# One-column activations around the norms of an eight-core macaron decoder block

## The chip, the cores and the metric

The kernel runs on one Trainium2 chip, on 8 cores that work independently, each on its own 2048 tokens. The time is the device time of the slowest core in microseconds (us).

## The reference

One decoder layer on `x` of shape (2, 8192, 1024), float32:

```python
x = x + 0.5 * swiglu(rmsnorm(x, ffn1_norm), ...)           # 1024 -> 2816 -> 1024
h = rmsnorm(x, mix_norm)
glu_a, glu_b, q, k, v, g_conv, g_attn = split(h @ w_in)
conv_out = silu(layernorm(causal_depthwise_conv(glu_a * sigmoid(glu_b)))) @ w_proj
attn_out = sliding_window_attention_with_sinks(rope(q), rope(k), v) @ w_o
x = x + (sigmoid(g_conv + b1) * conv_out + sigmoid(g_attn + b2) * attn_out) @ w_out
x = x + 0.5 * swiglu(rmsnorm(x, ffn2_norm), ...)
out = rmsnorm(x, final_norm)
```

`rmsnorm` divides by the root of the mean square over the 1024 channels; `layernorm` also takes the mean away.

## The kernel before

Each core holds its tokens with channels on the partitions, in four tiles of 512 tokens (t = 0 to 3) and a halo of 128 tokens (t = H). Two streams of steps are written out by hand: `ffn_stream` (both feed-forward networks) and `mixer_stream` (projection, convolution, attention, output). `schedule()` merges them into one list with a table of costs, and every engine's program walks through this one list, so the order on every engine is fixed. Engines wait for each other by semaphores only. `Plan` hands out the PSUM banks (four of them, `MAIN`, for the feed-forward steps), the temporary tiles `tm` and the slots for weight blocks.

ScalarE's program, `act_program`, is the one that matters here. It calculates the reciprocal roots as exp(-0.5 * ln(mean + eps)), all sigmoids by Tanh, and the softmax by Exp. There are four kinds of RMS norm: n1 ahead of the first feed-forward network (tiles 0 to 3 and halo), n2 ahead of the mixer (the same five), n3 ahead of the second network (four) and n4 at the end (four), 18 in all. A norm goes like this: ScalarE squares (L832 or L852), GpSimd adds the squares (L1156) or not, TensorE sums over channels by a matmul with ones (L687, L694), ScalarE takes Ln (L858) and Exp (L860), and VectorE scales the tile in eight steps (L988, or L994 for n4). The convolution's LayerNorm (step `lns`, one per tile) does the same with a Square at L930, a VectorE step at L1106 for the variance, Ln at L932 and Exp at L934. The FFN's steps (`gu`) are two groups of eight matmuls at L676, a Tanh at L866, and two VectorE steps at L999 and L1002 which free the two PSUM banks. Softmax exponentials are at L925, the gates' Tanh at L948, the LayerNorm's affine and Tanh at L939 and L942, the rotary tables' Sin at L882 and L883.

ScalarE holds the tables of one set of functions at a time. Nothing in the code loads them: the compiler puts a table load (`ACT_TABLE_LOAD` in the profile, with the line of the activation behind it) ahead of an activation whose function the set at hand lacks. The first activation of all, at L835, is a Square on a constant.

Of the kernel before, what the change touches and what calls it, by code (L numbers as in the profile page):

```python
# [7 lines left out]
AF = mybir.ActivationFunctionType  # L8
# [400 lines left out]
def build_nc():  # L409
# [20 lines left out]
    with ExitStack() as es:  # L430
        def sb(name, shape, dtype):
            return es.enter_context(nc.sbuf_tensor(name, shape, dtype))
# [45 lines left out]
        hcols = sb("hcols_sb", [128, 9, 8], F32)  # L478
        misc = sb("misc_sb", [128, 32], F32)
        sink8 = sb("sink8_sb", [128, 16], F32)  # L480
        sflat = S[:].rearrange("p a b c -> p (a b c)")
        Xh = sflat[:, 0:1024].rearrange("p (a b) -> p a b", a=8)
        cos_h, sin_h = sflat[:, 1024:1152], sflat[:, 1152:1280]
# [52 lines left out]
        fill = sem("fill")  # L536
        sqp = sem("sqp")
        warm = sem("warm")
        rt = sem("rt")
        xnk = sem("xnk")  # L540
        outk = sem("outk")
# [276 lines left out]
        def act_program(act):  # L818
            f_ = act.e.activation

            def fill_tile(*name):
# [3 lines left out]
                    act.wait_ge(*tile_free(before))  # L825
                return tile(*name)

            def square(src, N, first, name, ready):

                act.wait_ge(*ready)  # L830
                out = first if first is not None else fill_tile("sq", *name)
                f_(out=out[:, 0:N], in_=src, func=AF.Square).then_inc(sq.h, sq.mark(*name))  # L832
# [6 lines left out]
            for st in steps:  # L839
# [13 lines left out]
                elif kind in ("n1", "n2", "n3", "n4"):  # L853
                    N, p = width(t), bank(kind, t)
                    act.wait_ge(k_misc, k_misc.of(0))
                    act.wait_ge(mm, mm.of(kind, t))
                    out = fill_tile("n1", t) if kind == "n1" else acc_of(ACC[kind], t)
                    f_(out=out[:, 0:N], in_=p[:, 0:N], func=AF.Ln, scale=1.0 / D, bias=misc[:, 2:3]).then_inc(rt.h, rt.mark("ln", kind, t))  # L858
                    act.wait_ge(rt, rt.of("ln", kind, t))
                    f_(out=out[:, 0:N], in_=out[:, 0:N], func=AF.Exp, scale=-0.5).then_inc(rt.h, rt.mark("exp", kind, t))  # L860
                elif kind == "gu":
                    f, t, b = st[1:]
                    N = width(t)
                    act.wait_ge(mm, mm.of("g", f, t, b))
                    out = fill_tile("gu", f, t, b)
                    f_(out=out[:, 0:N], in_=bank("g", f, t, b)[:, 0:N], func=AF.Tanh, scale=0.5).then_inc(th.h, th.mark(f, t, b))  # L866
                elif kind == "dn":
                    f, t, dc = st[1:]
                    N = width(t)
                    if dc == 0 and t != H and ffn_before(f, t, 2):  # L870
                        g, x = ffn_before(f, t, 2)
                        act.wait_ge(*((outk, outk.of(x, 7)) if g else (xnk, xnk.of("n2", x, 7))))
                    square(x_of(t)[:, dc, 0:N], N, acc_of(f, t) if dc == 0 else None, ("dn", f, t, dc), (xk, xk.of("dn", f, t, dc)))
                elif kind == "wo":
                    t, dc = st[1:]
                    if dc == 0:
                        act.wait_ge(*((xnk, xnk.of("n3", t - 1, 7)) if t else (warm, warm.of(0))))
                    square(x_of(t)[:, dc, :], NT, accM[:] if dc == 0 else None, ("wo", t, dc), (xk, xk.of("wo", t, dc)))
                elif kind == "taba":
                    N = width(t)  # L880
                    act.wait_ge(tb, tb.of(t, 8))
                    f_(out=sin_of(t)[:, 0:N], in_=sin_of(t)[:, 0:N], func=AF.Sin, scale=misc[:, 1:2]).then_inc(ts.h, ts.mark("sin", t))  # L882
                    f_(out=cos_of(t)[:, 0:N], in_=cos_of(t)[:, 0:N], func=AF.Sin, scale=-1.0, bias=misc[:, 4:5]).then_inc(ts.h, ts.mark("cos", t))  # L883
                elif kind == "kv":
                    N = width(t)
                    for gp in range(2):
                        act.wait_ge(mm, mm.of("k", t, gp))
                        before = plan.qb.before["k", t, gp]
                        if before is not None:
                            act.wait_ge(mm, mm.of(before[0] + "r", *before[1:]))  # L890
                        f_(out=qb[:, plan.qb.slot["k", t, gp], 0:N], in_=bank("k", t, gp)[:, 0:N], func=AF.Copy).then_inc(qc_.h, qc_.mark("k", t, gp))
                    for bl in range(N // 128):
                        act.wait_ge(mm, mm.of("v", t, bl))
                        s = 0 if t == H else 1 + bl
                        if s == 4 and t:
                            act.wait_ge(ck, ck.of("v", t))
                        f_(out=V[:, s, :], in_=bank("v", t, bl)[:, 0:256], func=AF.Copy).then_inc(vk.h, vk.mark(t, bl))
                elif kind == "q":
                    t, qc = st[1:]
                    act.wait_ge(mm, mm.of("q", t, qc))  # L900
                    before = plan.qb.before["q", t, qc]
                    if before is not None:
                        act.wait_ge(mm, mm.of(before[0] + "r", *before[1:]))
                    f_(out=qb[:, plan.qb.slot["q", t, qc], :], in_=bank("q", t, qc)[:, :], func=AF.Copy).then_inc(qc_.h, qc_.mark("q", t, qc))
                elif kind == "glu":
                    t, cc = st[1:]
                    N = width(t)
                    act.wait_ge(mm, mm.of("gb", t, cc))
                    out = fill_tile("glu", t, cc)
                    f_(out=out[:, 0:N], in_=bank("gb", t, cc)[:, 0:N], func=AF.Tanh, scale=0.5).then_inc(gt.h, gt.mark(t, cc))  # L910
                elif kind == "conv":
                    t, cc = st[1:]
                    act.wait_ge(cv, cv.of(t, cc))
                    out = lnB[:] if cc == 0 else fill_tile("sq", "conv", t, cc)
                    if cc == 0 and t:
                        act.wait_ge(ly, ly.of("scale", t - 1, 7))
                    f_(out=out, in_=cvo[:, cc, :], func=AF.Square).then_inc(csq.h, csq.mark(t, cc))
                elif kind == "at":
                    t, k = st[1:]
                    w = t * UNITS + k  # L920
                    if 1 <= k <= UNITS:
                        u = w - 1
                        act.wait_ge(nx, nx.of(u))
                        for h in range(4):
                            f_(out=S[:, u % 3, h, 0:129], in_=S[:, u % 3, h, 0:129], func=AF.Exp, scale=0.125, bias=sm[:, u % 4, 1, h:h + 1],  # L925
                               accum_out=sm[:, u % 4, 2, h:h + 1]).then_inc(ex.h, ex.mark(u, h))
                elif kind == "lns":
                    act.wait_ge(mm, mm.of("p1", t))
                    out = fill_tile("lns", t)
                    f_(out=out, in_=bank("p1", t)[:, :], func=AF.Square, scale=1.0 / D).then_inc(lm.h, lm.mark(t))  # L930
                    act.wait_ge(lv, lv.of(t))
                    f_(out=out, in_=out, func=AF.Ln, bias=misc[:, 3:4]).then_inc(lr.h, lr.mark("ln", t))  # L932
                    act.wait_ge(lr, lr.of("ln", t))
                    f_(out=lnB[:], in_=out, func=AF.Exp, scale=-0.5).then_inc(lr.h, lr.mark("exp", t))  # L934
                elif kind == "lna" and 1 <= st[2] <= 8:
                    t, cc = st[1], st[2] - 1
                    y = cvo[:, cc, :]
                    act.wait_ge(lz, lz.of(t, cc))
                    f_(out=y, in_=y, func=AF.Identity, scale=hcols[:, C_LNG, cc:cc + 1], bias=hcols[:, C_LNB, cc:cc + 1]).then_inc(lt.h, lt.mark("affine", t, cc))  # L939
                    out = fill_tile("lna", t, cc)  # L940
                    act.wait_ge(lt, lt.of("affine", t, cc))
                    f_(out=out, in_=y, func=AF.Tanh).then_inc(lt.h, lt.mark("tanh", t, cc))  # L942
                elif kind == "gin":
                    t, dc = st[1:]
                    for x, y, col in (("pgc", "gc", C_GBC), ("pga", "ga", C_GBA)):
                        act.wait_ge(mm, mm.of(x, t, dc))
                        out = fill_tile(y, t, dc)
                        f_(out=out, in_=bank(x, t, dc)[:, :], func=AF.Tanh, scale=0.5, bias=hcols[:, col, dc:dc + 1]).then_inc(gg.h, gg.mark(x, t, dc))  # L948
# [472 lines left out]
```

## Time and profile before

| | |
|---|---|
| time, median of three runs | 1726.49 us (1725.78 to 1841.49) |
| span of the profiled execution, slowest core | 1719.9 us |
| spans of the eight cores | 1699.0 to 1719.9 us |
| TensorE busy | 1618.0 us (94%), 9060 matmuls |
| VectorE busy | 841.8 us (49%) |
| ScalarE busy | 528.1 us (31%), 1209 instructions |
| GpSimd busy | 477.1 us (28%) |

The profiled execution has a span, which runs from the first to the last instruction of its slowest core (core 5); the times are of whole executions and contain what lies around the span. The profiled execution's own time isn't given apart from these; the median lies 6.6 us above its span. A busy TensorE isn't TensorE at its peak, and idle time of an engine costs only if the work that ends last waits for it.

### The profile page before, as it was taken

What the parts mean: (1) busy time and instruction counts of PE and PEld (TensorE: products, weight loads), DVE (VectorE), ACT (ScalarE), POOL (GpSimd) and SP (SyncE); (2) the same over time, 40 slices, a digit from 0 to 9 for tenths busy, and PEclk for the clock granted to TensorE, in tenths of its full rate; (3) what the DMA queues carried; (4) which work ended last, traced back from release to release, by engine and by line L of the source; (5) the groups of instructions that cost most, each with busy time, mean ns of one, the idle gap of its engine ahead of it and who ended that gap; (6) DMA issues with size and microseconds to landing.
All of it is one profiled execution on the core that took longest, in us unless ns stands there. A gap on an engine that the chain in (4) does not pass through costs nothing.

```text
span 1719.9 us, 27912 instructions; the slowest of 8 cores (1699.0 to 1719.9 us)
## 1 busy us (share of the span) xinstructions
PE 1618.0 (94%) x9060; PEld 739.4 (43%) x9060; DVE 841.8 (49%) x1465; ACT 528.1 (31%) x1209; POOL 477.1 (28%) x535
## 2 busy tenths in 40 slices
PE   5899999998979999899999999999999999999996
PEld 2455555444434444344344443444443444443442
DVE  2444432555762536575254576723466772332432
ACT  3311122323441223352233234422333361311211
POOL 0001133224342342544122243513125451202002
PEclk9999999999989999999999999999999999999998
DMA  8799668788557568985944683557669875434532
GB/s 193 168 220 191 133 119 181 181 205 219 164 143 185 186 163 216 204 174 95 273 170 139 171 224 90 166 168 180 170 191 216 184 229 193 151 119 154 183 120 99
DMA packets 111292, 297.98 MB, mean 173 GB/s; under 512 B 13936, under 2 KB 35696, under 8 KB 110960
## 3 DMA queue, kind: packets, MB, share of 16 engines
q1 hardware_dynamic: 91040, 228.84, 43.0%
q0 software_dynamic: 19392, 66.27, 24.6%
q8 instruction: 78, 1.28, 0.3%
q10 hardware_dynamic: 720, 1.09, 0.2%
q14 instruction: 62, 0.51, 0.1%
HBM read 301.32 MB, written 67.37 MB: 214 GB/s over the span
## 4 chain that ended last, share of the span: by engine, by line
PE 78%; DMA 8%; DVE 6%; issue 3%; ACT 2%; POOL 2%; SPq 1%; DVEq 0%; ACTq 0%; POOLq 0%
PE ps L676 50%; PE ps L709 17%; DMA wac<-ws 3%; PE ps L806 3%; PE psb L676 2%; DMA RR<-ush 2%; PE ps L747 2%; DMA S<-xT 1%; DMA ush<-uT 1%; DVE tm L999 1%; DMA ws<-wd 1%; PE ps L783 1%; PE psb L764 1%; SPq L1273 1%; PE ps L772 1%
## 5 line engine op out<-in xcount | busy, mean ns | idle before, releaser
L676 PE MATMUL ps<-xnF,ws 128*128 128x512 bf16 x2464 | 558.0, 383 | 20.7 <-DVE tm L999 11.9
L676 PEld LDWEIGHTS ps<-xnF,ws 128*128 128x128 bf16 x2464 | 238.6, 98 | 326.7 <-issue 54.6
L676 PE MATMUL ps<-xnM,ws 128*128 128x512 bf16 x1536 | 351.6, 382 | 6.0 <-DVE tm L999 4.8
L709 PE MATMUL ps<-Hb,ws 128*128 128x512 bf16 x1232 | 270.8, 379 | 5.5 <-DMA ws<-wd 5.5
L999 DVE SCALAR_TENSOR_TENSOR tm<-tm,ps 128x512 f32<-128x512 f32 (+1 forms) x198 | 127.1, 642 | 255.4 <-ACT tm L866 253.4
L676 PEld LDWEIGHTS ps<-xnM,ws 128*128 128x128 bf16 x1536 | 147.9, 98 | 187.0 <-issue 21.6
L866 ACT ACTIVATE tm<-ps 128x512 f32<-128x512 f32 (+1 forms) x198 | 110.0, 559 | 365.9 <-PE ps L676 365.8
L709 PEld LDWEIGHTS ps<-Hb,ws 128*128 128x128 bf16 x1232 | 119.5, 98 | 152.4 <-issue 10.9
L1156 POOL TENSOR_TENSOR acc<-acc,tm 128x512 f32<-128x512 f32 x56 | 73.2, 1307 | 334.2 <-ACT tm L832 330.0
L676 PE MATMUL ps<-cq,ws 128*128 128x512 bf16 (+1 forms) x992 | 146.8, 302 | 0.6 <-DVE tm L999 0.3
L1007 DVE SCALAR_TENSOR_TENSOR X<-ps,X 128x512 f32<-128x512 f32 x64 | 43.7, 688 | 184.3 <-PE ps L709 180.3
L1002 DVE SCALAR_TENSOR_TENSOR Hb<-tm,ps 128x512 bf16<-128x512 f32 x154 | 105.9, 687 | 43.0 <-PE ps L676 36.6
L832 ACT ACTIVATE tm<-X 128x512 f32<-128x512 f32 x84 | 52.3, 628 | 231.1 <-DVE X L1007 203.8
L1125 DVE SCALAR_TENSOR_TENSOR tm<-tm,ps 128x512 f32<-128x512 f32 x64 | 43.8, 687 | 131.1 <-PE ps L676 131.1
L676 PEld LDWEIGHTS ps<-cq,ws 128*128 128x128 bf16 x992 | 78.4, 98 | 68.8 <-issue 4.5
L1203 POOL TENSOR_TENSOR Pr<-S,sm 128x512 bf16<-128x512 f32 x64 | 67.5, 1055 | 137.7 <-DVE sm L1066 120.7
L1142 POOL DMA_DIRECT2D ws<-wall x77 | 42.9, 558 | 212.9 <-PE ps L676 109.5
L1215 POOL TENSOR_TENSOR cq<-tm 128x512 bf16<-128x512 f32 x32 | 43.3, 1353 | 202.8 <-DVE tm L1125 202.8
L925 ACT ACTIVATE S<-S,sm 128x129 f32<-128x129 f32 x256 | 99.1, 392 | 0.0
L948 ACT ACTIVATE tm<-ps,hcols_sb 128x512 f32<-128x512 f32 x64 | 43.7, 687 | 142.9 <-PE ps L676 142.9
L747 PE MATMUL ps<-RR,ws 128*32 128x512 bf16 x1024 | 68.1, 412 | 14.1 <-DMA RR<-ush 14.1
L1174 POOL TENSOR_TENSOR cq<-tm 128x512 bf16<-128x512 f32 x32 | 40.4, 1266 | 69.6 <-DVE tm L968 69.6
(163 smaller groups left out, 1504.3 us busy)
## 6 DMA issues: line engine op xcount, KB each, us to landing
ws<-wac SPq DMA_DIRECT2D x225, 512.0 KB, 4.5
ws<-wall POOLq DMA_DIRECT2D x77, 512.0 KB, 8.6
wac<-ws SPq DMA_DIRECT2D x70, 512.0 KB, 8.1
ws<-wdc SPq DMA_DIRECT2D x64, 352.0 KB, 3.1
RR<-ush SPq DMA_DIRECT2D x128, 135.0 KB, 7.0
ws<-wd POOLq DMA_DIRECT2D x48, 352.0 KB, 6.8
wdc<-ws SPq DMA_DIRECT2D x32, 352.0 KB, 6.8
outT<-X SPq DMA_DIRECT2D x32, 256.0 KB, 4.1
```

The lines of the kernel that those rows point to most:

```text
L676: m = mul(p[:, 0:N], lhsT=w[:, c, sub * 128:sub * 128 + 128], rhs=rhs[:, c, 0:N], start=c == 0, stop=c == 7)
L709: m = mul(p[:, 0:N], lhsT=w[:, j, :], rhs=h[:, fc, 0:N], start=fc == 0, stop=fc == NFC - 1)
L747: m = mul(p[32 * g:32 * g + 32, :], lhsT=w[:, cc % 2, g, 32 * j:32 * j + 32], rhs=RR[:, cc % NRR, g, 4 * j:4 * j + NT], start=j == 0, stop ...
L806: m = mul(p[:, :], lhsT=w[:, c, dc % 2 * 128:dc % 2 * 128 + 128], rhs=merged(c), start=c == 0, stop=c == 7)
L832: f_(out=out[:, 0:N], in_=src, func=AF.Square).then_inc(sq.h, sq.mark(*name))
L866: f_(out=out[:, 0:N], in_=bank("g", f, t, b)[:, 0:N], func=AF.Tanh, scale=0.5).then_inc(th.h, th.mark(f, t, b))
L925: f_(out=S[:, u % 3, h, 0:129], in_=S[:, u % 3, h, 0:129], func=AF.Exp, scale=0.125, bias=sm[:, u % 4, 1, h:h + 1], accum_out=sm[:, u % 4, ...
L999: stt(out=y[:, 0:N], in0=y[:, 0:N], scalar=1.0, in1=bank("g", f, t, b)[:, 0:N], op0=ALU.add, op1=ALU.mult).then_inc(gs.h, gs.mark(f, t, b))
L1002: stt(out=h_of(f, t)[:, b, 0:N], in0=y[:, 0:N], scalar=0.5, in1=bank("u", f, t, b)[:, 0:N], op0=ALU.mult, op1=ALU.mult).then_inc(hk.h, hk. ...
L1125: stt(out=z, in0=z, scalar=1.0, in1=bank(p, t, dc)[:, :], op0=ALU.add, op1=ALU.mult).then_inc(gp_.h, gp_.mark(p, t, dc))
L1156: tt(out=a[:, 0:N], in0=a[:, 0:N], in1=tile("sq", *st)[:, 0:N], op=ALU.add).then_inc(ak.h, ak.mark(*st))
L1203: tt(out=Pr[:, u % 2, :, :], in0=S[:, u % 3, :, 0:128], in1=sm[:, u % 4, 3, :].rearrange("p (h k) -> p h k", k=1).to_broadcast([128, 4, 128]),
```

## The change

A helper `fetch_tables(i, func)` waits until its own earlier activations are done (semaphore `tab`) and then applies `func` to one column of the constant tile `misc`, writing to a new tile `dots` that nobody reads. It is called with Ln ahead of the wait for each norm's sum, ahead of the wait for the LayerNorm's variance, and with Tanh behind each exponential of a norm or LayerNorm, except that of the last norm. Nothing else is altered.

```diff
+        dots = sb("dots", [128, 2], F32)
...
+        tab = sem("tab")
...
+            def fetch_tables(i, func):
+
+                act.wait_ge(tab, tab.n)
+                f_(out=dots[:, i:i + 1], in_=misc[:, 2:3], func=func).then_inc(tab.h, tab.mark(tab.n))
...
                 elif kind in ("n1", "n2", "n3", "n4"):
                     N, p = width(t), bank(kind, t)
                     act.wait_ge(k_misc, k_misc.of(0))
+                    fetch_tables(0, AF.Ln)
                     act.wait_ge(mm, mm.of(kind, t))
                     out = fill_tile("n1", t) if kind == "n1" else acc_of(ACC[kind], t)
                     f_(out=out[:, 0:N], in_=p[:, 0:N], func=AF.Ln, scale=1.0 / D, bias=misc[:, 2:3]).then_inc(rt.h, rt.mark("ln", kind, t))
                     act.wait_ge(rt, rt.of("ln", kind, t))
                     f_(out=out[:, 0:N], in_=out[:, 0:N], func=AF.Exp, scale=-0.5).then_inc(rt.h, rt.mark("exp", kind, t))
+                    if (kind, t) != ("n4", NTILE - 1):
+                        fetch_tables(1, AF.Tanh)
...
                     f_(out=out, in_=bank("p1", t)[:, :], func=AF.Square, scale=1.0 / D).then_inc(lm.h, lm.mark(t))
+                    fetch_tables(0, AF.Ln)
                     act.wait_ge(lv, lv.of(t))
                     f_(out=out, in_=out, func=AF.Ln, bias=misc[:, 3:4]).then_inc(lr.h, lr.mark("ln", t))
                     act.wait_ge(lr, lr.of("ln", t))
                     f_(out=lnB[:], in_=out, func=AF.Exp, scale=-0.5).then_inc(lr.h, lr.mark("exp", t))
+                    fetch_tables(1, AF.Tanh)
```

## Rows read from the trace of the kernel before

**Rows 1.** The page: its first line, and the chain that ended last by engine.

```profile
span 1719.9 us, 27912 instructions; the slowest of 8 cores (1699.0 to 1719.9 us)
...
PE 78%; DMA 8%; DVE 6%; issue 3%; ACT 2%; POOL 2%; SPq 1%; DVEq 0%; ACTq 0%; POOLq 0%
```

**Rows 2.** ScalarE's groups by line and shape: busy us, mean ns, idle before.

```profile
L832 ACT ACTIVATE tm<-X 128x512 f32<-128x512 f32 x84 | 52.3, 628 | 231.1 <-DVE X L1007 203.8 <-DVE X L1012 24.9 <-POOL acc L1156 2.4
...
L866 ACT ACT_TABLE_LOAD x13 | 16.7, 1283 | 9.1 <-PE ps L676 9.0
L858 ACT ACT_TABLE_LOAD x13 | 16.7, 1283 | 21.9 <-PE psb L694 10.7 <-PE ps L694 6.4 <-PE ps L687 4.7
...
L932 ACT ACT_TABLE_LOAD x4 | 5.1, 1283 | 8.7 <-DVE tm L1106 8.7
...
L882 ACT ACTIVATE sin_t<-sin_t,misc_sb 128x512 f32<-128x512 f32 x4 | 2.9, 718 | 5.9 <-DVE cos_t L1037 5.8
...
L882 ACT ACT_TABLE_LOAD x2 | 2.6, 1283 | 0.0
...
L832 ACT ACTIVATE tm<-S 128x128 f32<-128x128 f32 x7 | 2.1, 304 | 1.0 <-DVE S L1007 1.0
...
L942 ACT ACT_TABLE_LOAD x1 | 1.3, 1283 | 0.1
```

**Rows 3.** Timeline of the end: start, us, instruction, idle before.

```profile
1705.91 0.63 ACT L832 ACTIVATE tm<-X 128x512 f32<-128x512 f32 x1 [4.12 <-DVE X L1007]
...
1709.32 1.28 ACT L858 ACT_TABLE_LOAD   x1 [2.79 <-PE ps L694]
```

**Rows 4.** Timeline at final norm 2, and one stretch's busy times and clock.

```profile
1604.38 1.28 ACT L858 ACT_TABLE_LOAD   x1 [1.92 <-PE ps L694]
...
1607.19 5.39 DVE L994 SCALAR_TENSOR_TENSOR X<-X,cols_sb,acc 128x512 f32<-128x512 f32 x8 [2.89 <-ACT acc L860]
...
1613.33 8.97 PE L676 MATMUL ps<-xnF,ws 128*128 128x512 bf16 x33 [2.12 <-DVE tm L999]
...
1611.00:1620.00 9.00, 6.88 (x25) 2.74 (x25) 5.52 (x9) 0.60 (x1) 0.00 (x0) 0.81 0.89 273
```

**Rows 5.** Timeline at the LayerNorm of tile 0.

```profile
455.73 1.28 ACT L932 ACT_TABLE_LOAD   x1 [2.29 <-DVE tm L1106]
...
458.49 1.28 ACT L866 ACT_TABLE_LOAD   x1
...
461.31 3.61 PE L676 MATMUL ps<-xnF,ws 128*128 128x512 bf16 x16 [0.46 <-DVE tm L999]
...
466.03 1.89 PE L676 MATMUL ps<-xnF,ws 128*128 128x512 bf16 x8 [1.11 <-DVE tm L999]
```

**Rows 6.** Timeline of the start, norms n1 of the halo and of tile 1.

```profile
40.75 1.28 ACT L866 ACT_TABLE_LOAD   x1 [1.10 <-PE ps L676]
...
54.55 1.28 ACT L858 ACT_TABLE_LOAD   x1 [2.99 <-PE ps L687]
...
63.61 11.56 PE L676 MATMUL ps<-xnM,ws 128*128 128x512 bf16 x45 [4.84 <-DVE tm L999]
```

**Rows 7.** Timeline where n3 of tile 1 and n2 of tile 2 meet.

```profile
910.26 1.28 ACT L858 ACT_TABLE_LOAD   x1 [1.92 <-PE psb L694]
...
910.87 13.98 PE L676 MATMUL ps<-xnF,ws 128*128 128x512 bf16 x64
...
912.87 0.67 ACT L858 ACTIVATE acc<-psb,misc_sb 128x512 f32<-128x512 f32 x1
...
916.27 0.69 DVE L999 SCALAR_TENSOR_TENSOR tm<-tm,ps 128x512 f32<-128x512 f32 x1 [6.09 <-ACT tm L866]
```

**Rows 8.** Timeline at n2 of halo and tile 0, and the stretch behind (clock third from the end).

```profile
299.98 0.35 ACT L858 ACTIVATE lnA<-psb,misc_sb 128x128 f32<-128x128 f32 x1
...
316.75 3.61 PE L676 MATMUL psb<-xnM,ws 128*128 128x512 bf16 x16 [1.48 <-DVE tm L968]
...
315.00:330.00 15.00, 12.84 (x75) 7.09 (x74) 6.52 (x14) 3.93 (x8) 4.47 (x6) 1.00 0.75 178
```

## The prediction, made before the changed kernel was timed

> **What bounds the kernel now.** I read the page's first and fourth part first: the span is 1719.9 us, and the chain that ended last lies on TensorE for 78% of it and on ScalarE for 2%, some 34 us [rows 1]. So the tables matter only at those places where the chain passes over ScalarE. Next come ScalarE's groups, kept apart by shape [rows 2]: a table load takes 1.28 us whichever function asks for it; 13 stand ahead of the norms' Ln (L858), 13 ahead of the FFN's Tanh (L866), 4 ahead of the LayerNorm's Ln (L932), 2 ahead of Sin (L882), 1 at L942; with 4 single ones at the gates' Tanh and at the very start they are 37. The rest of the reading is the timeline around these places, beside TensorE's own gaps: a load counts only if a TensorE gap (or the end of the program) follows from it. Such places are the last norm [rows 3], final norm 2 [rows 4], the LayerNorms of tiles 0 to 2 [rows 5] and the first two norms behind the start [rows 6]. In all of them the load starts when the awaited sum arrives, although ScalarE was idle before, as the bracket at the end of the row says.
>
> **What is added.** There are 18 RMS norms and 4 LayerNorms, so the change adds 22 one-column Ln and 21 one-column Tanh (none behind the last norm). From 512 to 128 columns a Square without a bias column goes from 628 to 304 ns [rows 2], which is 0.84 ns a column; at one column an estimate of 0.20 us is left. 43 of them are 8.6 us of ScalarE, which is busy for a third of the span and mostly ahead of its producers. The loads also grow in number, since a Tanh load now separates norms that shared a set: norm n1 of tile 2 from n2 of the halo (its Ln has no load ahead of it now, rows 8), and n3 of a tile from n2 of the next in three places, each with one more Ln load and one more Tanh load, 8 in all, 10.3 us. The function sets themselves should come out as now. They are chosen by what follows: 5 Sin activations need only 2 loads [rows 2], because the set loaded for some Tanh also holds Sin and that for others does not, so a Tanh load ahead of softmax will bring a set with Exp, as the one loaded at L866 behind a LayerNorm does now: the softmax line has no load of its own.
>
> **The end.** The last Square ends at 1706.54, the sum arrives at 1709.3 [rows 3]. Load and dummy need 1.28 + 0.20 = 1.48 us and fit in 2.79 us of idleness. The load leaves the path: -1.3 us, with nothing else late.
>
> **Final norm 2 (1604 us).** ScalarE was idle for 1.92 us ahead of the load [rows 4], so again 1.48 us fit. VectorE's eight scalings (5.39 us) follow, and the SwiGLU step whose PSUM bank TensorE needs is queued behind them: TensorE stands still for 2.12 us. With the load hidden the gap is 2.12 - 1.28 = 0.84 us: -1.3 us. After this gap the granted clock averages 0.81 over 9 us; 9 x 0.19 = 1.7 us of TensorE's time are lost to the lower level (1.2 GHz). Against it stand gaps of 1.48 us without any fall [rows 8]. I take it that a gap of 0.84 us doesn't bring the fall: -1.7 us, with ends 0 and -1.7. Together -3.0 us.
>
> **LayerNorms.** At tile 0 the load at 455.73 follows 2.29 us of idleness and disappears; the one at 458.49 (for Tanh) follows directly on the exponential and stays, with a dummy behind it. The Tanh and the softmax exponentials behind it start 1.28 - 0.20 = 1.08 us earlier. TensorE waits for them twice, 0.46 and then 1.11 us [rows 5]; these gaps shrink by 1.08 in all. The picture repeats at 737 and 1049 us, gaps included: 3 x 1.1 = -3.3 us. At tile 3 nothing of this reaches TensorE, and there the Tanh load now stands ahead of the softmax instead of at L942, which has its load later: taken as 0, with ends -1.3 (that load) and +1.3.
>
> **The start.** At 40.75 the Tanh load comes after 1.10 us of idleness: at most that is won. Some of TensorE's small gaps there hang on it, so I take 0.5, ends 0 and 1.1. At 54.55 the Ln load after 2.99 us of idleness hides fully; the eight scalings of n1 follow at once, and the 4.84 us gap at 63.61 ends with the first VectorE step behind them: -1.3 us. The gap stays at 3.5 us, so the clock falls as now. Together -1.8 us; ahead of 40 us TensorE waits for input transfers, and nothing is won.
>
> **Neighbouring norms.** At 910 the first Ln load hides in 1.92 us (-1.28), but between n3's exponential and n2's Ln now stand a Tanh load with its dummy and an Ln load with its dummy, and a third dummy ahead of the next Tanh: 2 x 1.28 + 3 x 0.20 - 1.28 = +1.9 us for that Tanh. VectorE's step that waited for it ran at 916.27 and ended at 916.96 [rows 7]. TensorE needs its bank after 32 matmuls of 0.218 us from 910.87, at 917.8: 0.8 us of slack, so a new stall of 1.9 - 0.8 = 1.1 us. The same at 1204: +2.2 us. At 585 n3's scalings keep VectorE busy meanwhile and TensorE still has a long run of the down projection's matmuls ahead: 0. Behind them queue the k and v copies, which are not late.
>
> **Halo norm.** At 299.98 the Ln runs without a load [rows 8]. With the Tanh set put in behind n1 of tile 2, it needs one, ScalarE having only just finished a Square. n2 of tile 0 follows with a Tanh between. One new load of 1.28 and four dummies of 0.20 are added, and about 0.8 us of them goes into ScalarE's short idle time there and the overlap of its instructions: the Tanh behind both norms comes 1.3 us later. TensorE's gap at 316.75 hangs on VectorE's scalings behind that Tanh: 1.48 becomes 2.7 us: +1.2 us. A gap of that size lies beyond the 2.12 us after which the clock fell: +1.4 us, taken as likely (ends 0 and +1.7). Together +2.6 us.
>
> All other loads move with no TensorE gap near them: 0. No DMA is moved; SP and the POOL queue are untouched, though releases come a little earlier or later.
>
> **Sum.** -1.3 - 3.0 - 3.3 - 1.8 + 2.2 + 2.6 = -4.6 us: a span of 1715.3. The median shown is 1726.5 against a span of 1719.9, 6.6 us around it, unchanged: 1726.5 - 4.6 = 1721.9 us.
>
> **A rule against the change.** Where n3 and n2 meet, one load serves two norms: the second Ln at 912.87 has none of its own [rows 7]. The Trainium skill, "ScalarE: Activation LUTs", section "Table sets: the hidden batching unit", says that activations should be batched by set, all of one set before the next, and that Ln and Exp need one load together. By that rule the change undoes batching that exists, and the first rival below is the outcome; by my sum it loses only 4.8 of 9.4 us won.
>
> **Rivals.**
> *The split batches decide (slower).* Place: Ln load between n3 and n2. Price: if the stall at 585, 910 and 1204 is the full 1.9 us and each brings a clock fall of 1.7 us, 10.8 us, with 2.6 at the halo 13.4 against 9.4 won: +4 us, 1730.5. It decides from a delay beyond TensorE's 0.8 us slack by another 0.8, where a gap comes near 2 us. For it: the order is fixed and both loads surely come. Against it: that slack, and the work left at 585. Chance 0.17.
> *The gains in the middle are lost again.* DMA waits of TensorE stand behind the LayerNorms of tiles 0 and 1, and they may end at the same time as before. Then only the end and final norm 2 remain, -4.3, against +4.8: about 1727. For it: the DMA engines are busy for most of the span; against it: most transfers are released by TensorE's own progress. Chance 0.20.
> *The change doesn't do what it says.* If the dummy Tanh chose a set without Exp, each softmax step beside a Tanh would reload both ways: 64 steps x 2 x 1.28 = 164 us on ScalarE, part of it on the path, 1800 us or more. Against it: today's first Tanh behind Ln gets the set with Exp. Chance 0.02.
> *More is won*, where smaller gaps also take clock falls away in places that I took as unchanged (the start, the halo): another 3 to 5 us, 1718. Chance 0.13.
> The forecast keeps 0.48. It alone spans 1718 to 1726; with the rivals on both sides the range is 1714 to 1730. 2% is 34 us, about what a measurement can tell here from no change: faster by over 2% 0.01, within 0.96, slower 0.03 (the wrong set, or something of its kind).
>
> **What would show it.** In the profile after: 45 loads instead of 37; no idle-then-load ahead of L858 and L932 at 54, 455, 1604 and 1709 us; the last Ln directly after the sum; TensorE's gap near 1613 down to 0.8 us and no lower clock behind it; gaps of 0.46 and 1.11 us at the LayerNorms shrunk to one of about 0.5; new gaps of about 1.1 us near 918 and 1211; the gap at 317 up to 2.7 us. The prediction is wrong if loads exceed 45 by much, if the new gaps are 2 us or more, or if the gain at the LayerNorms comes back as a longer DMA wait.

## The result and the profile after

| | before | changed |
|---|---|---|
| median of 20 runs each, us | 1726.13 | 1719.22 |
| ratio, 95% interval | 1 | 0.9959 (0.9944 to 0.9974) |
| span of the profiled execution, slowest core, us | 1719.9 | 1719.2 |
| table loads | 37 | 45 |

The kernel is 0.41% faster, -7.1 us (-9.7 to -4.5). Forecast were -4.6 us and 1721.9 us. All ratios here leave out the executions in which the cores of a die ran for a stretch at a lower granted clock, as these took up to 16% longer, before and after alike. The two spans say little about the change: in each execution the spans of the eight cores, which run the same program, lie some 20 us apart, and the slowest core sets the time.

The page after, first its first line, busy time of the engines, and the chain by engine:

```profile
span 1719.2 us, 28005 instructions; the slowest of 8 cores (1696.2 to 1719.2 us)
...
PE 1620.5 (94%) x9060; PEld 739.8 (43%) x9060; DVE 842.6 (49%) x1465; ACT 545.5 (32%) x1260; POOL 477.7 (28%) x535
...
PE 79%; DMA 8%; DVE 5%; issue 3%; ACT 2%; SPq 1%; POOL 1%; DVEq 0%; ACTq 0%; POOLq 0%
```

ScalarE's groups after that concern loads, as in [rows 2] (columns: busy us, mean ns, idle before):

```profile
L833 ACT ACT_TABLE_LOAD x42 | 53.9, 1283 | 0.9
...
L833 ACT ACTIVATE dots<-misc_sb 128x1 f32<-128x1 f32 x43 | 8.7, 202 | 0.5
L892 ACT ACT_TABLE_LOAD x2 | 2.6, 1283 | 0.0
L842 ACT ACT_TABLE_LOAD x1 | 1.3, 1283 | 1.6 <-DVE onesf_sb L983 1.6
```

All loads but the first and those of Sin have moved to the one-column activations (L833), which take 0.20 us each, and no load has any sizeable idle time in front of it: they start when the instruction before them ends, not when a sum arrives. They are 45, and ScalarE is busy 17 us longer.

Because the program is the same on all cores, the time between two given matmuls can be compared core by core. The table below was worked out from the traces: the stages are named by their place in the kernel before, the last six columns are experiments described below, and a figure is the median over the cores whose matmul records are complete, us. In the upper ones the cores agree to 0.05 us, except where a fall of the granted clock adds 1.7 us on some of them and, in the stage at 1197 us, where waits add 0.7 to 2.0 us on one or two cores of some kernels; the lower ones also contain waits for transfers and scatter by 1 us and more.

```
stage         before  changed  Ln only  chosen  behind wait  Tanh only  squares  unsplit
290 to 335     44.90   46.15    44.90    44.90    46.15        45.97     44.91    44.90
895 to 935     39.88   41.11    39.88    39.88    42.53        42.24     40.14    39.88
1030 to 1070   40.06   38.61    38.51    38.50    40.03        39.87     39.87    38.58
1197 to 1230   32.96   33.90    32.68    32.70    35.87        36.72     32.69    32.70
1598 to 1640   41.95   38.98    38.99    38.99    40.41        40.27     40.27    38.99

45 to 75       29.95   27.83    28.56    26.99    30.04        30.76     30.34    27.80
730 to 760     30.43   29.51    29.90    29.95    31.16        31.26     30.95    30.04
1700 to end    19.85   19.93    19.34    19.41    20.50        19.82     19.82    19.47
```

The places of the prediction after the change, all on the slowest core (core 1) unless said otherwise; columns are start, us, instruction, and idle time with what ended it. Final norm 2, with the stretch behind it (the clock is the third figure from the end), as in [rows 4]:

```profile
1604.43 1.28 ACT L833 ACT_TABLE_LOAD   x1
...
1605.73 0.20 ACT L833 ACTIVATE dots<-misc_sb 128x1 f32<-128x1 f32 x1
...
1606.35 0.69 ACT L866 ACTIVATE acc<-ps,misc_sb 128x512 f32<-128x512 f32 x1 [0.42 <-PE ps L696]
...
1614.00 4.26 PE L678 MATMUL ps<-xnF,ws 128*128 128x512 bf16 x19 [0.84 <-DVE tm L1011]
...
1614.00:1623.00 9.00, 9.00 (x42) 4.11 (x43) 4.69 (x7) 1.25 (x3) 0.00 (x0) 1.00 0.83 239
```

The load now runs while the sum is still being made, the Ln starts directly behind it, TensorE's gap is 0.84 instead of 2.12 us, and the clock stays at the full level (2.4 GHz).

Where n3 of tile 1 and n2 of tile 2 meet, as in [rows 7]:

```profile
902.94 1.28 ACT L833 ACT_TABLE_LOAD   x1
...
904.86 0.69 ACT L866 ACTIVATE accM<-psb,misc_sb 128x512 f32<-128x512 f32 x1 [0.42 <-PE psb L696]
...
906.28 1.28 ACT L833 ACT_TABLE_LOAD   x1
...
907.86 1.28 ACT L833 ACT_TABLE_LOAD   x1
...
909.26 0.67 ACT L866 ACTIVATE acc<-psb,misc_sb 128x512 f32<-128x512 f32 x1
...
910.67 1.28 ACT L833 ACT_TABLE_LOAD   x1
...
912.75 0.69 DVE L1011 SCALAR_TENSOR_TENSOR tm<-tm,ps 128x512 f32<-128x512 f32 x1 [7.99 <-ACT tm L876]
...
913.59 7.07 PE L678 MATMUL ps<-xnF,ws 128*128 128x512 bf16 x32 [1.06 <-DVE tm L1011]
```

Four loads stand where there were two; the VectorE step waits 7.99 instead of 6.09 us, and TensorE has a gap of 1.06 us that it didn't have. The halo's norm (core 1, as in [rows 8], with the stretch behind):

```profile
294.19 1.28 ACT L833 ACT_TABLE_LOAD   x1
...
312.10 3.61 PE L678 MATMUL psb<-xnM,ws 128*128 128x512 bf16 x16 [2.19 <-DVE tm L980]
...
311.00:329.00 18.00, 16.22 (x90) 8.66 (x91) 7.67 (x15) 4.52 (x9) 6.25 (x8) 1.00 0.67 148
```

The gap has grown from 1.48 to 2.19 us, and the clock did not fall. The LayerNorm of tile 0, as in [rows 5]:

```profile
446.01 1.28 ACT L833 ACT_TABLE_LOAD   x1
...
449.37 0.72 ACT L943 ACTIVATE tm<-tm,misc_sb 128x512 f32<-128x512 f32 x1 [1.86 <-DVE tm L1118]
...
450.83 1.28 ACT L833 ACT_TABLE_LOAD   x1
...
458.47 1.89 PE L678 MATMUL ps<-xnF,ws 128*128 128x512 bf16 x8 [0.55 <-DVE tm L1011]
```

Of the gaps of 0.46 and 1.11 us one of 0.55 us is left. The start on core 5, which answers to [rows 6], with the clock behind the gap:

```profile
50.92 1.28 ACT L833 ACT_TABLE_LOAD   x1
...
61.67 4.65 PE L678 MATMUL ps<-xnM,ws 128*128 128x512 bf16 x13 [3.57 <-DVE tm L1011]
...
61.00:67.00 6.00, 5.33 (x17) 2.18 (x18) 2.28 (x5) 0.60 (x1) 0.00 (x0) 0.72 0.25 101
```

The gap there is 2.15 to 3.57 us long, depending on the core, and behind it the clock fell on 4 of 8 cores only; in the kernel before it fell on all 8. Where it still falls, the stage at 45 us takes 28.67 us, and where it doesn't, 26.99 us. Core 7 is one without a fall:

```profile
61.25 5.12 PE L678 MATMUL ps<-xnM,ws 128*128 128x512 bf16 x23 [2.39 <-DVE tm L1011]
...
55.00:75.00 20.00, 17.61 (x94) 8.51 (x93) 11.94 (x19) 4.64 (x8) 1.59 (x3) 1.00 0.72 167
```

The end on core 1, which answers to [rows 3]; behind it stands the last sum of the kernel before, on core 5:

```profile
1705.55 1.28 ACT L833 ACT_TABLE_LOAD   x1
...
1707.14 2.04 PE L696 MATMUL ps<-acc,onesf_sb 128*128 128x512 f32 x2 [3.19 <-POOL acc L1168]
...
1709.28 0.69 ACT L866 ACTIVATE acc<-ps,misc_sb 128x512 f32<-128x512 f32 x1 [2.23 <-PE ps L696]
```

```profile
1708.14 1.10 PE L694 MATMUL ps<-acc,onesf_sb 128*128 128x512 f32 x2 [3.19 <-POOL acc L1156]
```

The last load is hidden and the Ln follows the sum at once, but the sum itself takes 2.04 us instead of 1.10 us; over the eight cores the medians are 1.22 us before and 1.91 us after. The last stage is not shorter at all (19.93 against 19.85 us).

### The profile page after: what moved, and what is told of

It reads as the page before. It is cut to its first block, busy times and chain, and to the rows that moved or that the text cites. A ratio compares the mean times of both kernels' runs of the same rounds, so it can differ in the third digit from the quotient of the medians.

```text
span 1719.2 us, 28005 instructions; the slowest of 8 cores (1696.2 to 1719.2 us)
## 1 busy us (share of the span) xinstructions
PE 1620.5 (94%) x9060; PEld 739.8 (43%) x9060; DVE 842.6 (49%) x1465; ACT 545.5 (32%) x1260; POOL 477.7 (28%) x535
## 3 DMA queue, kind: packets, MB, share of 16 engines
q8 instruction: 78, 1.28, 0.3%
## 4 chain that ended last, share of the span: by engine, by line
PE 79%; DMA 8%; DVE 5%; issue 3%; ACT 2%; SPq 1%; POOL 1%; DVEq 0%; ACTq 0%; POOLq 0%
PE ps L678 51%; PE ps L711 17%; PE ps L808 3%; DMA wac<-ws 3%; PE psb L678 2%; PE ps L749 2%; DMA RR<-ush 2%; DMA ws<-wd 1%; DMA S<-xT 1%; SPq L1285 1%; PE ps L785 1%; PE psb L766 1%; DVE tm L1011 1%; PE ps L774 1%; DVE X L1006 1%
## 5 line engine op out<-in xcount | busy, mean ns | idle before, releaser
L1227 POOL TENSOR_TENSOR cq<-tm 128x512 bf16<-128x512 f32 x32 | 43.3, 1353 | 202.8 <-DVE tm L1137 202.8
L927 ACT ACTIVATE tm<-cq 128x512 f32<-128x512 f32 x28 | 17.7, 631 | 140.7 <-DVE cq L1070 140.7
```

## The experiments

All are the changed kernel with an edit; ratios are to the kernel before.

**Only the Ln.**

```diff
-                    if (kind, t) != ("n4", NTILE - 1):
-                        fetch_tables(1, AF.Tanh)
...
-                    fetch_tables(1, AF.Tanh)
```

> Only the one-column Ln stay; those with Tanh behind the exponentials are gone. My theory (hidden Ln loads win, the Tanh loads mostly cost): 37 loads as in the kernel before; at 910 and 1204 no new gap of TensorE (now 1.06 us each), the gap at 317 back at 1.5 us; the gap at 1611 stays at 0.84 us without a lower clock; the end stays 1.3 us shorter. Sum against the kernel before: -1.3 (end) -3.0 (final norm 2) -3 x 1.3 (LayerNorms) -1.3 (start) = -9.5 us, some 2 to 3 us better than the change. Rival (the Tanh loads moved ahead are what wins): no better than the kernel before by more than 2 us. Rival (the gain is only a luckier meeting of DMA transfers): gaps as in the kernel before.

0.9947 (0.9928 to 0.9966), -9.1 us. 37 loads. The stages at 895, 1197 and 290 us are back or slightly below those of the kernel before, the stage at 1598 keeps its 3.0 us. The Ln alone carry the whole gain. The miss is the last stage: 0.5 us shorter, not 1.3.

**Only the Tanh.**

```diff
-                    fetch_tables(0, AF.Ln)
                     act.wait_ge(mm, mm.of(kind, t))
...
-                    fetch_tables(0, AF.Ln)
                     act.wait_ge(lv, lv.of(t))
```

> Only the one-column Tanh stay; those with Ln are gone. My theory: 45 loads, all Ln loads again exposed behind their sums, so the gap near 1611 is 2.1 us with the lower clock behind it, the end as before, the gaps of 0.46 and 1.1 us at the LayerNorms as before; where n3 meets n2 (910, 1204) the Tanh comes some 3 us later than before, 0.8 us of it slack: new gaps of about 2.2 us. Sum: +4.4, +1 at the halo, -0.5 at the start, +0.2 here and there: +5 us against the kernel before (up to +9 if the clock falls behind the new gaps). Rival (Tanh loads moved ahead win): faster than before by 3 us or more.

1.0025 (0.9997 to 1.0053), +4.3 us: at or above the kernel before. 45 loads, and new gaps of 2.19 us at 901 and 1199 us on core 0, as expected; the two stages are 2.4 and 3.8 us longer, the second with a fall of the clock on 5 of 8 cores. The first of the gaps:

```profile
901.77 3.65 PE L678 MATMUL ps<-xnF,ws 128*128 128x512 bf16 x10 [2.19 <-DVE tm L1009]
```

The lower clock behind the gap near 1611 us, also expected, came on 2 of 8 cores only (40.27 us in that stage). The rival, that moving Tanh loads wins by 3 us or more, is out.

**The Ln behind the wait.**

```diff
-                    fetch_tables(0, AF.Ln)
                     act.wait_ge(mm, mm.of(kind, t))
+                    fetch_tables(0, AF.Ln)
...
-                    fetch_tables(0, AF.Ln)
                     act.wait_ge(lv, lv.of(t))
+                    fetch_tables(0, AF.Ln)
```

> All one-column activations of the change, but those with Ln stand behind the wait for the sum (or the variance), so that the same 45 loads happen and nothing hides them. My theory: +8 us against the kernel before: 0.2 us at each exposed Ln, new gaps of about 2.6 us at 910 and 1204 (3.4 us of delay less 0.8 us of slack), 1.4 us at the halo, gap near 1611 at 2.3 us with the lower clock. Rival (it is not the position but the sets chosen, or the one-column activations as such, that moves the time): as the change, -7 us.

1.0066 (1.0034 to 1.0098), +11 us (+6 to +17). The same loads as the change, in the same order between the same activations; only their place against the wait differs, and with it the sign. Core 0 at the meeting of n3 and n2 (start, us, instruction, idle):

```profile
913.57 1.28 ACT L833 ACT_TABLE_LOAD   x1
...
919.30 5.95 PE L678 MATMUL ps<-xnF,ws 128*128 128x512 bf16 x19 [2.49 <-DVE tm L1011]
```

The gap is 2.49 us, against 2.6 expected and 1.06 in the change. Here too the lower clock near 1611 us came on 2 of 8 cores only.

**Chosen places.** Ln where the set at hand is another one, Tanh only at the two norms behind the start.

```diff
-                    fetch_tables(0, AF.Ln)
+                    if kind in ("n1", "n3", "n4") or (kind, t) == ("n2", 0):
+                        fetch_tables(0, AF.Ln)
...
-                    if (kind, t) != ("n4", NTILE - 1):
+                    if (kind, t) in (("n1", 0), ("n1", H)):
                         fetch_tables(1, AF.Tanh)
...
-                    fetch_tables(1, AF.Tanh)
```

> One-column Ln only where a sum is awaited and the set is another one (n1, n3, n4, n2 of tile 0, LayerNorm), Tanh only behind n1 of tile 0 and of the halo. My theory: what the Ln alone win plus 0.5 us at the start: -10 us against the kernel before, 3 us better than the change, 37 loads, none of the new gaps. Rival: within 1 us of the change, because what TensorE gains comes back as longer waits for the transfers of u (line of RR).

0.9951 (0.9933 to 0.9970), -8.4 us. The stages are those of the Ln alone. The start is shorter by 1.6 us in the median, but this stage scatters by as much from core to core. It can't be told from the version with the Ln alone.

**The last norm alone.**

```diff
-                    fetch_tables(0, AF.Ln)
+                    if (kind, t) == ("n4", NTILE - 1):
+                        fetch_tables(0, AF.Ln)
```

and without any Tanh and without the LayerNorm's Ln.

> Of the change only the one-column Ln ahead of the last norm's sum is left. Theory A (the lower clock under the last sum comes from what the shorter gap at final norm 2 did to the timing ahead of it): the last two matmuls take 1.1 to 1.3 us as in the kernel before, the whole 1.28 us are won in the last stage (18.6 instead of 19.9 us), every other stage as before; sum -1.3 us. Theory B (something in the one-column Ln at the end itself slows the sum): the last matmuls take 1.9 us, the last stage stays near 19.4 us.

0.9992 (0.9977 to 1.0007). The last stage is 18.53 us in the median instead of 19.85, -1.32 us, and the last sum takes 1.10 us. Its end on core 1:

```profile
1709.85 1.28 ACT L833 ACT_TABLE_LOAD   x1
...
1711.44 1.10 PE L696 MATMUL ps<-acc,onesf_sb 128*128 128x512 f32 x2 [3.19 <-POOL acc L1165]
```

So the one-column Ln doesn't slow the sum (1.10 to 1.32 us on 7 of 8 cores; on core 0 it took 2.04 us, as it did on one core of the kernel before). The stage at 1598 was 40.27 us, 1.7 us less than in the kernel before although nothing differs there: the gap of 2.12 us brought the lower clock on 2 of 8 cores only, in the kernel before on 6 of 8.

**Final norm 2 alone.** The same edit with `("n4", 2)`.

> Of the change only the one-column Ln ahead of final norm 2 is left. Theory A: the stage from 1598 to 1640 us takes 39.0 instead of 41.9 us on all cores, 1.28 us by the load and the rest by the lower clock that doesn't come; the last two matmuls take 1.9 instead of 1.2 us, although nothing is changed there, so the last stage is longer by 0.7 us. Sum -2.3 us. Theory B: the stage is 39.0 us, and the last stage is as before, 19.9 us.

0.9985 (0.9968 to 1.0003). The stage at 1598 is 38.99 us on all cores, and the last stage, in which nothing is changed, is 21.00 instead of 19.85 us (0.7 us more was expected, it is 1.15). Its end on core 7:

```profile
1705.96 1.87 PE L696 MATMUL ps<-acc,onesf_sb 128*128 128x512 f32 x2 [3.19 <-POOL acc L1165]
1707.92 1.28 ACT L867 ACT_TABLE_LOAD   x1 [3.56 <-PE ps L696]
```

The median of the last sum over the cores is 2.04 us. Theory A holds: what is won at final norm 2 costs 0.7 to 0.9 us at the end. It is the shorter gap that does it, and not the missing fall of the clock behind that gap: with the last norm alone the fall near 1611 us was missing on 6 of 8 cores too, and on 5 of them the sum took 1.10 us. The clock of the stretch with the sum, first this kernel, then the one with the last norm alone (third figure from the end):

```profile
1705.00:1712.00 7.00, 1.87 (x2) 0.33 (x2) 1.27 (x2) 2.60 (x3) 0.82 (x1) 0.58 0.00 0
```

```profile
1705.00:1712.00 7.00, 3.81 (x18) 1.56 (x15) 0.69 (x1) 2.20 (x4) 2.52 (x2) 1.00 0.00 0
```

In the first the lower level (1.2 GHz) covers nearly the whole sum, as a mean of 0.58 leaves the upper one to the first 1.1 us of the 7; in the second the clock is still at the upper one at 1712.00, half a microsecond into the sum. The gap ahead of the sum is 3.19 us in both.

**Squares in place of Ln and Tanh.**

```diff
-                f_(out=dots[:, i:i + 1], in_=misc[:, 2:3], func=func).then_inc(tab.h, tab.mark(tab.n))
+                f_(out=dots[:, i:i + 1], in_=misc[:, 2:3], func=AF.Square).then_inc(tab.h, tab.mark(tab.n))
```

> The 43 one-column activations stay where the change has them, but all of them are a Square, which every set seems to hold (it never had a load of its own behind the first). My theory: the loads are the 37 of the kernel before, the gaps too, and the activations cost 0.2 us only where ScalarE is awaited: +0.2 us at each of the three LayerNorms and near 0 elsewhere, in all +1 us, not to be told from 0. Rival (the waits and activations themselves change the time, by their pace or their place in the queue): 3 us or more either way.

1.0000 (0.9980 to 1.0019). Loads stay at the lines and in the numbers of the kernel before. ScalarE's group for the one-column activations:

```profile
L833 ACT ACTIVATE dots<-misc_sb 128x1 f32<-128x1 f32 x43 | 8.2, 190 | 0.3
```

8.2 us of them change the upper stages by -0.3 to +0.3 us, the last of those apart, where the clock fall came on 3 of 8 cores instead of 6. The activations and their waits by themselves move the time by no more than the interval allows, some 3 us either way, and the stages by 0.3 us; what the change does beyond that, it does by its loads.

**The change without the split batches.**

```diff
-                    fetch_tables(0, AF.Ln)
+                    if (kind, t) != ("n2", H) and (kind != "n2" or t < 1):
+                        fetch_tables(0, AF.Ln)
...
-                    if (kind, t) != ("n4", NTILE - 1):
+                    if (kind, t) not in (("n4", NTILE - 1), ("n1", 2), ("n3", 0), ("n3", 1), ("n3", 2)):
                         fetch_tables(1, AF.Tanh)
```

> The change without its Tanh between n3 and the next n2 (tiles 0 to 2) and between n1 of tile 2 and the halo's n2, and without the Ln that has no load to fetch then. My theory: 37 loads; stages 895 to 935 and 1197 to 1230 back at 39.9 and at or below 32.9 us (from 41.1 and 33.9), 290 to 335 back at 44.9 us (from 46.15); everything else as in the change: 3.4 us better than the change, -10.5 us against the kernel before. Rival (the added loads are not what costs there): those stages as in the change.

0.9962 (0.9923 to 1.0001), too wide to rank it. It has 37 loads. Its stages decide: 44.90, 39.88 and 32.70 us, so the added loads cost the change 1.25 + 1.23 + 1.20 = 3.7 us, and the stages at 1030 and 1598 us stay as in the change.

**The change and the Ln alone once more**, on one chip.

> The change itself, once more, on the same chip as the next run. My theory: 0.996 of the kernel before; stages 290 to 335, 895 to 935 and 1197 to 1230 at 46.15, 41.1 and 33.9 us on every core, 1598 to 1640 at 39.0 us.

> Only the one-column Ln, once more, on the same chip. My theory: the stages named above at 44.9, 39.9, 32.7 and 39.0 us, so 3.7 us better than the change in what repeats, 0.994 of the kernel before. Rival: no difference to the change, since waits for transfers, which scatter by several us from core to core, make up for it.

0.9967 (0.9950 to 0.9984) and 0.9945 (0.9916 to 0.9974). The stages repeat on the median to 0.02 us: 46.15, 41.11, 33.90 and 38.99 us against 44.91, 39.88, 32.69 and 38.99 us. That the Ln alone beat the change is shown by these stages, both times; the two ratios' intervals still overlap. The spans averaged over all eight cores, which scatter less than those of the slowest, are 1709.0 us before, 1703.5 us with the change and 1700.3 us with the Ln alone: 3.2 us between the two, with a standard error of 0.8. It is the version to keep: faster than the kernel before (0.9947 and 0.9945), at or below the change, and with fewer instructions.

## Why the prediction was right, and where its sizes were off

Direction and mechanism held: hidden Ln loads win, split neighbours lose. The total, -4.6 us, lies inside the measured -9.7 to -4.5 us, at its edge. Two steps missed, the end (an overlap taken to be free) and the halo norm (a clock fall taken as likely), and a third, the clock at the start, missed by a term that the prediction set to nothing. Point by point:

- *45 loads, sets chosen by what follows, 0.20 us for an activation*: as predicted (42 + 2 + 1 loads, 202 ns). No softmax exponential got a load.
- *Final norm 2, -3.0 us*: -2.97 us in the trace. Half of the argument was less certain than stated: 1.28 us are sure, the other 1.7 us are a clock fall that the kernel before had on 6 of 8 cores in the profiled execution, and the kernels with the same gap on 3 (squares), 2 (Tanh alone) and 2 (last norm alone). With 13 of 32 cores this place is worth an estimated 1.3 + 0.7 = 2.0 us in an ordinary execution.
- *The end, -1.3 us*: failed in the change, +0.1 us in the median. The load was hidden, worth 1.32 us when it is done alone, but the step "with nothing else late" missed that the last sum runs behind a gap of 3.19 us, and that a shorter gap at final norm 2 lets the lower clock catch it: 1.91 instead of 1.22 us. That is 0.7 of the 1.4 us missed. Another 0.4 us lies behind VectorE's last step, where the output is still on its way (2.78 us to the end instead of 2.35 in the median), which nothing in the change explains; in the repeat the stage took 19.44 us, 0.4 us less than before the change.
- *LayerNorms, -1.1 us each*: -1.45 us for tile 2, where nothing scatters; of it 1.0 us is the two gaps (0.46 and 1.10 to 0.54 us), the rest smaller gaps ahead, which the one-column activations alone also shift (-0.19 us with squares). For tile 1 the stage from 735 to 760 us, which leaves the waits for transfers out, goes from 23.96 to 22.77 us: -1.19 us. Tile 0 shows -0.2 us (440 to 480 us) among waits that scatter by 1 to 2 us.
- *The start, -1.8 us*: -2.1 us in the median, but not by the terms of the sum. The gap of 4.84 us is 3.57 us on core 5, and on the cores where the clock still fell the stage is 1.28 us shorter (29.95 to 28.67 us), just the hidden load. "The clock falls as now" failed on the other 4 of 8 cores, which took 26.99 us. The 0.5 us taken for the Tanh load at 40.75 us lies ahead of this stage, among waits for inputs, and isn't shown. Over all profiles the fall came on 23 of 48 cores where the Ln load is hidden at this place, and on 48 of 48 where it isn't.
- *Neighbouring norms, +2.2 us*: +1.23 and +0.94 us, gaps of 1.06 us at both. The stall at tile 0 didn't come, as predicted: TensorE's gap near 580 us is 3.13 us before and after.
- *Halo norm, +2.6 us*: the mis-sized term. It measured +1.25 us; the gap grew by 0.7 us to 2.19 us instead of to 2.7 us (of the rest, 0.38 us is a new gap ahead of it), and the fall of the clock, taken as likely, came on no core. So 2.12 us was no bound beyond which the clock falls.

These places add to about -4.4 us (-2.1, +1.25, -0.2, -1.2, -1.45, +1.23, +0.94, -2.97, +0.1), or to -3.4 us with the estimate for final norm 2. That they come so near to the forecast of -4.6 us is luck: 1.4 us too much at the end and 0.9 us at the first LayerNorm stand against 1.35 us at the halo, 0.35 us at the third LayerNorm and 0.3 us at the start. The measured ratios give -7.1 and, the second time, -5.7 us. So 1 to 4 us of the measured gain have no place in this account. They may be noise or lie in the waits for transfers; neither is shown.

The 6.6 us between span and median, which the prediction carried over unchanged, don't lie around the span: the profiled execution of the change took 1720.29 us with a span of 1719.2 us. The difference compared one execution's span with the median of others.

The rivals: *split batches decide* had a mechanism that is there, but too high a price, 3.7 us instead of 13.4: the stalls were 1.06 us each at two of the three places, none at the third, and no clock fell behind them or at the halo. The Trainium skill, "ScalarE: Activation LUTs", section "Table sets: the hidden batching unit", asks for activations to be batched by set. The trace agrees at 910 and 1204 us and at the halo, where splitting a batch cost 1.20 to 1.25 us each; near 585 us it cost TensorE nothing. The Ln alone split no batch and added no load. *The gains in the middle are lost again* didn't happen at tiles 1 and 2; at tile 0 it may have, for 0.9 us, which stays open. *The change doesn't do what it says* didn't happen. *More is won* happened in part, at the start, but not at the halo, where no clock fell before either.

What a load costs was measured by itself with the last norm alone: 1.28 us in the timeline, 1.32 us off the last stage. The Trainium skill, "ScalarE: Activation LUTs", section "What ACT_TABLE_LOAD costs", counts 2.66 us for a switch, of which 1283 ns are the load and the rest a drain. The trace agrees with the 1283 ns, but shows no drain: the instruction behind a load starts 0.01 us after its end (1605.73 behind 1604.43 + 1.283, and so behind every load of these two profiles), and hiding the load is worth 1.3 us; the measurement decides.

## What to carry to other kernels

In this kernel an automatic table load ran behind the wait of the activation it serves; a one-column activation of the same function ahead of that wait moved it into idle time for 0.2 us. Load and activation together take 1.48 us, so they vanish where the engine idles at least that long ahead of a result that others wait for. Put one only where the set really changes at that place: returning to the other set at once, ahead of need, splits neighbours that shared a load and here gave back 3.7 us. Before adding up what is won at several places, look at what the clock does at the next long gap, because here a gain of 1.28 us moved the fall onto other work.

## What the runs showed of the hardware

- The same gap in TensorE's work doesn't always bring the lower clock. The gap of 2.12 us near 1611 us did on 6 of 8 cores in one kernel and on 2 of 8 in another; one of 2.19 us near 317 us on none, one of 2.19 us near 901 us (with the Tanh alone) on 3. A gap of 3.57 us near 61 us (the Ln alone, core 1) didn't bring it either. Where it comes it costs 1.7 us (41.95 against 40.27 us for the same stage).
- Removing 1.28 us of waiting at 1604 us made two untouched matmuls 100 us later take up to 2.05 instead of 1.1 us: they took 1.4 us or more on 52 of 56 cores in the seven profiles with that edit, and on 3 of 40 in the five without. With it the clock fell between 0.8 us ahead and 1.0 us behind their start, without it 0.7 to 2.1 us behind it, on these three cores apart. Why the fall lies earlier against the same gap of 3.19 us stays open.
- The set loaded for a function isn't always the same: the loads for a Tanh near 57 and 873 us also brought Sin, those behind a LayerNorm also Exp, as the softmax needed no load. So five pairs of Sin needed two loads of their own, before and after. This fits a choice by what follows, which no run here tested by itself.
